# A bias strip stored once, and query rows kept mirrored, in a decoder trunk on one core

### Which function is being tuned?

```python
def block(args):                       # a block of 128 query rows
    blk, qb = args
    q_pos = blk * Q_BLOCK + jnp.arange(Q_BLOCK)
    dist = q_pos[:, None] - k_pos[None, :]
    bias = rel_bias[t5_bucket(jnp.maximum(dist, 0))]
    s = jnp.einsum('bmqd,bmkd->bmqk', qb, k) + jnp.moveaxis(bias, -1, 0).astype(jnp.float32)
    s = jnp.where(dist[None, None] >= 0, s, NEG_INF)
    p = jax.nn.softmax(s, axis=-1).reshape(B, H, 2, Q_BLOCK, S)
    a = p[:, :, 0] - lam * p[:, :, 1]
    return jnp.einsum('bhqk,bhkd->bhqd', a, v)
```

### What does the change do?

The strip is stored once, 8 rows of 384 values. The load reads it with steps of +1 from partition to partition and +1 along the row, which gives the bias of query row 127 - p to partition p. To match, the query tiles of attention (groups 0 and 3 of the projection) are written with the columns of each 128-token block in reverse, by ScalarE as well as by VectorE. Where `am` is turned, a product with the reversed identity `flip` stands in place of the transpose by the identity, and puts the rows back in order. `flip` is a sixth constant loaded at the start.

```diff
--- before.py
+++ after.py
@@ -106,7 +106,7 @@
     RET_START = (39, 42, 47, 49)
 
 
-    scratch = nc.dram_tensor("bias_strip", (BD, P, SPAN), F32, kind="Internal").ap()
+    scratch = nc.dram_tensor("bias_strip", (BD, SPAN), F32, kind="Internal").ap()
 
     NEAR = P + max(POOL_WINDOWS)
 
@@ -154,6 +154,7 @@
             mt = sb("mt", [P, 2, S], stack=mixer)
             onehot = sb("onehot", [NB + 1, SPAN], stack=mixer)
             relb = sb("relb", [NB + 1, BD], stack=mixer)
+            flip = sb("flip", [P, P], stack=mixer)
             strip = sc[0:BD, 0, :]
             lamv = sb("lamv", [P, 4], stack=mixer)
             lamp = sb("lamp", [P, 4], stack=mixer)
@@ -164,7 +165,7 @@
             rden = sb("rden", [P, 4], stack=mixer)
         gate = bias
         CONSTS = [(relb[0:NB, :], rel_bias), (onehot[:, :], bucket_onehot), (lamv[:, :], lam),
-                  (ident[:, :], ident_in), (sub[:, :], subln)]
+                  (ident[:, :], ident_in), (flip[:, :], flip_in), (sub[:, :], subln)]
         TABLES = [(cos[:, :], rot_cos), (sin[:, :], rot_sin), (dec[:, :, :], decay), (pscale[:, :], pool_scale),
                   (pool_m[:, :, :], pool_matrix), (cw[:, :, :, :], conv)]
         N_CONST = len(CONSTS)
@@ -265,12 +266,25 @@
 
             return ps[:, 2 * (i % 2):2 * (i % 2) + 2, :]
 
+        def by_block(view):
+
+            return view.rearrange("p t (b s) -> p t b s", b=2)
+
+        def mirrored(view):
+
+            return by_block(view)[:, :, :, ::-1]
+
         def acc_out(i):
 
             G, t, _, _ = ACCS[i]
             if G >= 12:
                 return gate[:, 4 * (G - 12) + t:4 * (G - 12) + t + 2, :]
-            return (qb, kb)[G % 3][G // 3 % 2][:, t:t + 2, :]
+            dst = (qb, kb)[G % 3][G // 3 % 2][:, t:t + 2, :]
+            return mirrored(dst) if G == 3 else dst
+
+        def like_out(i, view):
+
+            return by_block(view) if ACCS[i][0] == 3 else view
 
         def wide_bank(G):
 
@@ -503,7 +517,8 @@
                 if a:
                     pe.wait_ge(ssq_kept, a)
                 for c in range(3):
-                    mm = pe.transpose(ps[:, 6, c * P:(c + 1) * P], am[:, c * P:(c + 1) * P], ident[:, :])
+                    mm = pe.matmul(ps[:, 6, c * P:(c + 1) * P], am[:, c * P:(c + 1) * P], flip[:, :], start=c == 0,
+                                   stop=True, skip_group_check=True)
                 mm.then_inc(turned, 1)
 
             def attend(a):
@@ -788,7 +803,7 @@
 
                 _, _, n, units = ACCS[i]
                 sc_e.wait_ge(w_used, KT * (n + units))
-                a_.activation(acc_out(i), acc_banks(i)[:, :, 0:S], ACT.Copy).then_inc(half_in, 1)
+                a_.activation(acc_out(i), like_out(i, acc_banks(i)[:, :, 0:S]), ACT.Copy).then_inc(half_in, 1)
 
             def ret_gate(g):
                 sc_e.wait_ge(evacuated, 20 + 2 * (g + 1))
@@ -819,8 +834,10 @@
                 w_hi(n, 0, n % 4, 16 * (n // 4 + 1))
                 if n == 4:
                     sc_e.wait_ge(w_used, KT * 4)
-                    a_.activation(qb[0][:, :, :], acc_banks(0).rearrange("p b (t s) -> p (b t) s", t=2),
-                                  ACT.Copy).then_inc(evacuated, 2)
+                    for b in range(2):
+                        last = a_.activation(mirrored(qb[0][:, 2 * b:2 * b + 2, :]),
+                                             by_block(acc_banks(0)[:, b, :].rearrange("p (t s) -> p t s", t=2)), ACT.Copy)
+                    last.then_inc(evacuated, 2)
                     square(0, 0)
                     square(0, 1)
                 if n == 5:
@@ -833,14 +850,14 @@
                     sc_e.wait_ge(strip_mm, 1)
                     a_.activation(strip, ps[0:BD, 4, 0:SPAN], ACT.Copy).then_inc(strip_sb, 1)
                     sc_e.wait_ge(strip_sb, 1)
-                    sc_e.dma_start(scratch, strip.unsqueeze(1).to_broadcast([BD, P, SPAN])).then_inc(strip_out, 16)
+                    sc_e.dma_start(scratch, strip).then_inc(strip_out, 16)
                 if n == 8:
                     sc_e.wait_ge(lam_sum, 1)
                     a_.activation(lamp[:, 2:4], ps[:, 5, 0:2], ACT.Exp).then_inc(lam_exp, 1)
                 if n == 9:
                     sc_e.wait_ge(strip_out, 16)
 
-                    sc_e.dma_start(bias[:, :, :], bass.AP(scratch.tensor, P - 1, [[SPAN - 1, P], [P * SPAN, BD], [1, S]])
+                    sc_e.dma_start(bias[:, :, :], bass.AP(scratch.tensor, 0, [[1, P], [SPAN, BD], [1, S]])
                                    ).then_inc(bias_in, 16)
                 for a, at in enumerate(ATTN_START):
                     if n == at + 1:
@@ -1116,19 +1133,21 @@
                 dst = acc_out(i)
                 halves = sum(GROUPS[a[0]][1] == "f" for a in ACCS[:i + 1])
                 ve.wait_ge(half_in, halves)
-                add = ve.tensor_tensor(dst, dst, acc[:, :, S:2 * S], ALU.add)
+                add = ve.tensor_tensor(dst, dst, like_out(i, acc[:, :, S:2 * S]), ALU.add)
                 if i == 1:
                     add.then_inc(evacuated, 1)
                     return
                 add.then_inc(half_sum, 1)
                 ve.wait_ge(half_sum, halves - 1)
-                ve.tensor_tensor(dst, dst, rstd_2, ALU.mult).then_inc(evacuated, 1)
+                ve.tensor_tensor(dst, dst, like_out(i, rstd_2), ALU.mult).then_inc(evacuated, 1)
 
             def scale_first():
 
                 ve.wait_ge(evacuated, 3)
                 ve.wait_ge(rstd_ready, 1)
-                ve.tensor_tensor(qb[0][:, :, :], qb[0][:, :, :], rstd_4, ALU.mult)
+                for b in range(2):
+                    q = mirrored(qb[0][:, 2 * b:2 * b + 2, :])
+                    ve.tensor_tensor(q, q, by_block(rstd_2), ALU.mult)
                 ve.tensor_tensor(kb[0][:, 0:2, :], kb[0][:, 0:2, :], rstd_2, ALU.mult)
 
             def softmax_front(a):
```

### What did one profiled run look like?

One profiled execution on the slowest core, in us unless ns is written; L12 is line 12 of the kernel. 1 busy time (PEld: TensorE's weight loads), 2 busy tenths in 40 slices (PEclk: granted clock), 3 DMA queues, 4 the chain that ended last, 5 costly groups with the idle time before them and its releaser, 6 DMA issues.

```text
span 1998.7 us, 31309 instructions
## 1 busy us (share of the span) xinstructions
PE 1957.4 (98%) x11082; PEld 1705.8 (85%) x11082; DVE 1390.9 (70%) x2148; ACT 1110.2 (56%) x1843; POOL 48.2 (2%) x53
## 2 busy tenths in 40 slices
PE   8599999999999999999999999999999999999998
PEld 8488888888888888888888887888888888888887
DVE  6366786767877777777655555877777777755554
ACT  6255544555666666665555545665565565644443
POOL 0000422000000000000000000000000000000000
PEclk9799999999999999999999998999999999999999
DMA  9655555555555555554565553555555555545653
GB/s 316 158 168 170 168 170 169 171 188 190 190 189 189 189 189 189 189 189 168 190 211 189 189 178 120 188 189 189 189 182 182 184 188 189 188 162 182 206 189 106
DMA packets 206074, 366.41 MB, mean 183 GB/s; under 512 B 6547, under 2 KB 49972, under 8 KB 206004
## 3 DMA queue, kind: packets, MB, share of 16 engines
q1 hardware_dynamic: 203244, 362.27, 53.3%
q10 hardware_dynamic: 2760, 3.19, 0.9%
HBM read 361.76 MB, written 3.67 MB: 183 GB/s over the span
## 4 chain that ended last, share of the span: by engine, by line
PE 95%; DMA 2%; DVE 2%; ACT 1%; issue 0%; DVEq 0%; ACTq 0%; SPq 0%
PE ps L372 52%; PE ps L374 27%; PE ps L422 6%; PE ps L424 3%; DMA bias_strip<-sc 2%; PE ps L454 2%; PE ps L456 2%; PE ps L457 2%; DVE lo L1065 1%; PE ps L438 0%; PE ps L441 0%; PE ps L440 0%; ACT hi L712 0%; PE ps L383 0%; PE ps L560 0%
## 5 line engine op out<-in xcount | busy, mean ns | idle before, releaser
L1065 DVE TENSOR_TENSOR lo<-raw,hi 128x512 fp32r<-128x512 f32 x1360 | 927.0, 697 | 551.4 <-ACT hi L712 546.3
L712 ACT ACTIVATE hi<-raw 128x512 fp32r<-128x512 f32 x1352 | 842.4, 630 | 831.3 <-PE ps L374 674.9
L372 PE MATMUL ps<-h,hi 128*128 128x512 f32 x2816 | 989.3, 396 | 4.8 <-DVE x L1370 3.3
L374 PE MATMUL ps<-h,lo 128*128 128x256 f32 x2816 | 790.7, 281 | 0.0
L372 PEld LDWEIGHTS ps<-h,hi 128*128 128x128 f32 x2816 | 529.1, 188 | 130.3 <-DVE x L1370 3.5
L374 PEld LDWEIGHTS ps<-h,lo 128*128 128x128 f32 x2816 | 533.3, 189 | 0.0
L372 PE MATMUL ps<-act,hi 128*128 128x512 f32 x1392 | 487.2, 395 | 0.0
L374 PE MATMUL ps<-act,lo 128*128 128x256 f32 x1392 | 390.4, 280 | 0.0
L372 PEld LDWEIGHTS ps<-act,hi 128*128 128x128 f32 x1392 | 260.9, 187 | 61.2
L374 PEld LDWEIGHTS ps<-act,lo 128*128 128x128 f32 x1392 | 263.0, 189 | 0.0
L422 PE MATMUL ps<-h,hi 128*128 128x512 f32 x576 | 205.6, 400 | 1.0 <-DVE lo L1065 1.0
(11 more groups left out here) (175 smaller groups left out, 1144.8 us busy)
## 6 DMA issues: line engine op xcount, KB each, us to landing
raw<-in_w_up SPq DMA_DIRECT2D x176, 1024.0 KB, 4.8
raw<-in_w_down SPq DMA_DIRECT2D x88, 1024.0 KB, 5.1
raw<-in_w_in SPq DMA_DIRECT2D x54, 1024.0 KB, 5.2
raw<-in_w_out SPq DMA_DIRECT2D x16, 1024.0 KB, 5.1
raw<-in_pool_w SPq DMA_DIRECT2D x4, 1024.0 KB, 5.2
raw<-in_w_in SPq DMA_DIRECT2D x8, 256.0 KB, 4.3
bias_strip<-sc ACTq DMA_DIRECT2D x1, 1536.0 KB
x<-in_xT SPq DMA_DIRECT2D x8, 128.0 KB, 4.1
```

Of the source, the lines that this page charges most:

```text
L372: pe.matmul(ps[:, bank + m, :], hi[:, kt, c], mv, start=first and kt == 0, stop=False, skip_group_check=True)
L374: mm = pe.matmul(ps[:, bank + m, S:2 * S], lo[:, kt, c], mv[:, 0:S], start=False, stop=last and kt == KT - 1, skip_group_check=True)
L712: a_.activation(hi[:, kt, :], raw[:, slot, kt, :], ACT.Copy).then_inc(hi_done, 1)
L1065: ve.tensor_tensor(lo[:, kt, :], raw[:, slot, kt, :], hi[:, kt, :].bitcast(F32), ALU.subtract).then_inc(lo_done, 1)
```

### How fast was the old version?

| | before |
|---|---|
| time, median of 3 (lowest to highest) | 1996.65 us (1987.09 to 2000.33) |
| the profiled execution: its span (no other time is given for it) | 1998.7 us |
| TensorE busy | 1957.4 us, 98% |
| TensorE weight load busy | 1705.8 us, 85% |
| VectorE busy | 1390.9 us, 70% |
| ScalarE busy | 1110.2 us, 56% |
| chain that ended last, by engine | PE 95%, DMA 2%, DVE 2%, ACT 1% |
| strip store, `bias_strip<-sc` | 1,536 KB, one issue |
| bias load, `bias<-bias_strip` | 1,024 KB, one issue, 6.1 us to landing |

### What was expected?

TensorE, busy 98% of the span, was taken as the bound; -19.7 (hole) - 1.35 (half clock) + 1.4 (turns) + 0.2 (mirrored writes) = -19.4 us gave 1977 us, with 1968 to 1985 us to hold it 8 times in 10.

### What happened to the run time?

The kernel now needs 1.2% less time.

| | before | after |
|---|---|---|
| time, median (lowest to highest) | 1998.49 us (1987.09 to 2015.26), 4 runs | 1970.99 us (1962.31 to 1979.08), 4 runs |
| ratio of the times, 95% interval | | 0.9882 (0.9845 to 0.9918) |
| the profiled execution: its time and its span | span 1998.7 us | time 1979.08 us, span 1976.9 us |
| TensorE busy | 1957.4 us, 98% | 1955.4 us, 99% |
| TensorE's hole near 67 us | 19.66 us | none |

The kernel became faster by 1.2% (0.8 to 1.6%) by the ratio with the interval. The quotient of the two medians is 0.986, 27.5 us. The times of one and the same kernel fall into groups some 12 to 14 us apart, before as well as after; the last part says where that probably comes from, and it is why the two profiled executions, span against span, are the closer comparison: 1998.7 - 1976.9 = 21.8 us.

The account below looks back on a forecast made before the run.

Parts of the forecast that it names:

- The hole of 19.66 us goes: TensorE's standstill from 67.37 to 87.03 us, while ScalarE waits for the strip store, disappears: -19.7 us.
- 1.35 us of half-speed matmuls go with it: Six TensorE matmuls after the hole, 0.455 us apart instead of 0.23 at the half clock, regain their pace: -1.35 us.
- The small store lands within 11 us: The 12 KB strip store lands within the 11 us ScalarE is busy anyway, so the wait at the load goes.
- The load has some 20 us to spare and is not slower from 12 KB than from 1,536 KB: Bias load, issued near 62 us, keeps its size and 1 KB pieces (6.1 us before), some 20 us to spare.
- The forecast's strongest way to a loss: Bias load's 1,024 pieces from the same 12 KB take 55 us, stalling VectorE's first softmax: 1999 us; no separate chance given.
- 12 turns at 0.115 us more each, 1.4 us: On TensorE, each turn by the identity becomes a full fp32 matmul, one pass more each: +1.4 us.
- Mirrored writes cost 0.2 us: Reversed writes on ScalarE and VectorE; only the first scaling, split where TensorE waits for VectorE, may cost 0.2 us.
- The sum, 1977 us: Whole kernel: all terms together give -19.4 us, so 1977 us, almost exactly at 1%.

### Why was the prediction right?

The main cause: a store that took 34.03 us to land made TensorE run out of rounded weights for 19.66 us, as ScalarE, which rounds them, waited 23.7 us for it. Storing the strip once ended that. With the store alone changed and nothing mirrored, the kernel took 1970.45 us against 1997.56 us before (ratio 0.984, 0.9771 to 0.9909), and the profiled span fell by 22.0 us; the full change gave 21.8 us. With the query rows mirrored and the strip still stored 128-fold the hole was 20.03 us and the ratio 0.9973 (0.9928 to 1.0017).

Step by step:

- *The hole of 19.66 us goes.* It did. After the change TensorE's only wait between 60 and 75 us is 0.39 us long, and the first scores start at 83.44 us instead of 105.23 us.
- *1.35 us of half-speed matmuls go with it.* They did: the granted clock was 0.50 from 86 to 90 us before and is 1.00 from 60 to 85 us after. These two terms make 21.0 of the 21.8 us by which the first scores moved; 0.4 us more is an earlier start of unit 9 (61.18 against 61.61 us), ahead of where the hole was. The other 0.4 us were not followed up.
- *The small store lands within 11 us.* ScalarE issued the load 10.1 us after the store without having to wait. The landing itself has no row of its own.
- *The load has some 20 us to spare and is not slower from 12 KB than from 1,536 KB.* It landed in 5.8 us (6.1 before), at 66.6 us, 17 us before the first scores and 18 us before VectorE added the bias to them. The forecast's strongest way to a loss, a load of 55 us from one small region, did not happen.
- *12 turns at 0.115 us more each, 1.4 us.* Each turn of three takes 0.67 us instead of 0.33, so 4 x 0.34 = 1.4 us of TensorE. From the first scores to the start of the last turn, with three turns in between, the chain takes 108.72 us after and 107.66 us before: 1.1 us, as the term has it. At the end of the run so little can't be seen.
- *Mirrored writes cost 0.2 us.* Less: TensorE's wait at unit 9 went from 0.34 to 0.39 us. A scaling of a query tile has a mean of 692 ns with and without reversed ones among them. The term of 0.2 us was too large, by less than 0.2 us.
- *The sum, 1977 us.* 19.4 us of gain was forecast; the spans show 21.8 us, the ratio gives 1.2%, or 23.6 us of 1998.5, and the medians are 27.5 us apart. Up to the last turn the forecast has 19.8 us (all terms but the fourth turn) and the traces show 20.7 us. The other 1.1 us of the spans come from behind the start of that turn, where the change alters no instruction but the turn itself. The median is 6 us below the forecast, inside its range, but two of the four runs, 1965.43 and 1962.31 us, lie below that range. The step that was too simple is the end of the sum, where one sum was taken from one median: a layer of the MLP runs at one of two paces, 2% apart, and the times of one kernel lie in groups 12 to 14 us apart. That the median came out inside the range, and the gain above 1% instead of just under it, is in part luck; the interval, 0.8 to 1.6%, holds both sides of 1%.

One thing the forecast did not see did not hurt it. The store was held to cost only through ScalarE's wait. When that wait was given to GpSimd and the store left as it was, the kernel took 1976.99 us (ratio 0.9909), the profiled span fell by only 11.0 us, and a hole of 9.12 us stayed, because a weight load issued at 57.01 us landed only at 85.63 us, behind the store. Had the change moved the wait and not shrunk the store, the same sum would have been wrong by half.

And the reason for the 34 us was not in the forecast, which spoke of 1,536 KB against 12 KB. The bytes were not it: the same 1,536 KB stored from 16 partitions landed in 18.7 us and from 128 partitions in 8.8 us, and with the latter the hole was gone (ratio 0.9818, 0.9759 to 0.9877), though nothing else had changed but one small copy on VectorE and the place of one small product. It was the 8 source rows. Why few source rows are slow is open in part, as the last section says.

### What carries over to other kernels?

When a store is slow, look at how many partitions it reads from before you count its bytes: spreading the same copy over 128 rows instead of 8 took a quarter of the time and was worth as much here as removing 127 of 128 copies. A wait in the order of an engine that feeds the bound engine costs the bound engine that time less its head start, the work that it has already handed over (23.7 us of wait made a hole of 19.66 us, 8.3 us one of 4.33 us, a head start of 4.0 us both times); moving the wait to an idle engine is only a cure if the slow transfer doesn't also hold up what the feeder needs next. Before trusting a gain of 1%, see whether the bound engine keeps one pace in both executions.

### What did the runs show of the hardware?

A store whose source is few partitions is slow by piece, not only by engines. 1,536 B pieces took 0.216 us of an engine's time from 8 partitions, 0.19 us from 16 and 0.065 us from 128, and the 1.57 MB landed in 34.0, 18.7 and 8.8 us: 46, 84 and 179 GB/s, each time with weight loads beside them. So from 8 to 16 rows a piece costs nearly the same and more engines work at once (the store took 42.3%, then 78.3% of all 16 engines' time), and from 16 to 128 rows the piece itself gets cheaper. In the hole of before (68 to 86 us), the DMA engines' mean busy share was 0.50. The Trainium skill, DMA: Bandwidth & Descriptors, section Why a DMA increments its semaphore by 16 and not by 1, has a copy run on the largest number of engines up to 16 that divides the slowest dimension of both sides, which for 8 rows is 8; the share of one half agrees. The Trainium skill, SBUF — State Buffer, section Door 1: The DMA port swizzle, puts partitions 0 to 31 on 8 ports, 4 neighbouring ones on each, at about 27 GB/s a port; by that page the estimate for 8 rows is 54 GB/s and for 16 rows 109 GB/s, and the 46 and 84 GB/s here lie 15 and 23% below those. The copy from 16 rows, which kept 78.3% of all 16 engines' time busy and was still slow, points to the ports rather than the engines; a copy from 8 rows that lie 4 apart, which would settle it, was not tried.

A slow copy on one queue holds up another queue's loads: with the store from 8 rows on its way, weight loads of 1,024 KB took 24.9 us in the median instead of 5.2 us, and one of them 28.3 us (28.6 us where GpSimd waited for the store). It is not the size of the copy: beside the same 1,536 KB from 128 rows such a load took 5.4 us, and from 16 rows 14.8 us in the median of two.

TensorE runs the same loop at two paces, at the full granted clock, without a wait. Two stretches of 400 us, one in each MLP layer (us, PE busy and count, PEld, DVE, ACT, POOL, granted clock, DMA share, GB/s), before, after, and with the store from 16 rows:

```profile
600.00:1000.00 400.00, 400.00 (x2310) 352.69 (x2310) 308.48 (x477) 240.28 (x391) 0.00 (x0) 1.00 0.54 186
1400.00:1800.00 400.00, 400.00 (x2266) 346.86 (x2265) 299.00 (x460) 233.45 (x380) 0.00 (x0) 1.00 0.54 184
```

```profile
600.00:1000.00 400.00, 400.00 (x2265) 346.98 (x2265) 299.35 (x460) 234.68 (x380) 0.00 (x0) 1.00 0.56 183
1400.00:1800.00 400.00, 400.00 (x2310) 349.81 (x2309) 300.22 (x462) 237.35 (x386) 0.00 (x0) 1.00 0.57 189
```

```profile
600.00:1000.00 400.00, 400.00 (x2309) 352.73 (x2308) 303.59 (x468) 237.94 (x386) 0.00 (x0) 1.00 0.56 187
1400.00:1800.00 400.00, 400.00 (x2309) 349.83 (x2308) 298.07 (x457) 236.50 (x385) 0.00 (x0) 1.00 0.57 189
```

2,310 matmuls in 400 us or 2,266, at a clock of 1.00 each time. It is not a matter of missing records: before, pairs of matmuls start 0.347 us apart at 1050 us and 0.354 us apart at 1550 us. Before, the second layer was the slower one, as in the other four experiments; after, the first; with 16 rows neither, and that would account for its span (1969.7 us) being the shortest of all in spite of a hole of 4.3 us. All the other spans hold one slow layer each and can be compared, though not closer than the 4 us that the kernel with the mirrored side alone was found to be off behind its last turn. (2310 - 2266) / 2310 of the some 740 us of one layer is 14 us, about the distance between the groups of times (before: near 1986, 1998 and 2011 us; after: near 1964 and 1978 us), as if none, one or both layers ran slow. The paces are shown in the profiled executions alone; that they make the groups of the times is inferred, and what picks the pace is open. It also sets the limit of what a pair of spans can show here: an effect of 1.4 us is read from its own rows, not from the end.
